# Two empty turns removed from VectorE's streams in a WKV-7 recurrence

### What does this kernel compute?

```python
def wkv7_step(state, inp):
    r, w, k, v, a, b = inp
    sa = jnp.einsum('...ij,...j->...i', state, a)
    state = (state * w[..., None, :] + sa[..., :, None] * b[..., None, :]
             + v[..., :, None] * k[..., None, :])
    y = jnp.einsum('...ij,...j->...i', state, r)
    return state, y
...
    y_sum = y[0] + jnp.flip(y[1], axis=1)
    out = layer_norm_3(y_sum, lnx_g.reshape(C_HEADS, C_HEAD_DIM),
                     lnx_b.reshape(C_HEADS, C_HEAD_DIM), GN_EPS)
```

### Which lines change?

Two empty steps go. In the body the "y own" addition comes in step 11 of its stream instead of step 12 (counted from 0); in the chain the addition of "rw y" comes in step 12 instead of step 13. In VectorE's inverse stream step 11 is L976, step 12 the copies L981 and step 13 L988; TensorE computes "rw y own" (L3105) in step 12 of its body stream, behind step 12 of the inverse. Within a turn the streams go in the order chain, inverse, body, head, tail.

```diff
@@ dve_rw_body
         dve_rw_picked(v, i, 3)
         yield
-        yield
         if d == 1:
             v.wait_ge(*at("mm", "rw y own", i))
             v.wait_ge(*at("out", "rw y own", i - 1))
             v.tt(Y4(ft), Y4(ft), bank("rw y own", i), ADD).then_inc(v.inc(s, "out", "rw y own", i), 1)
```

### What does the profiler show before the change?

How to read it: one execution, slowest core, us unless ns; L and a number is a source line. 1 busy time by engine, 2 the same in 40 slices (tenths; PEclk the granted TensorE clock), 3 DMA queues, 4 the chain that set the end, 5 groups by cost and what they waited for, 6 DMA issues and landing times.

```text
span 4674.6 us, 66069 instructions
## 1 busy us (share of the span) xinstructions
PE 4411.9 (94%) x28828; PEld 3260.3 (70%) x28828; DVE 2557.2 (55%) x4444; ACT 808.4 (17%) x1453; POOL 171.2 (4%) x280
## 2 busy tenths in 40 slices
PE   8999998999998999799999999998999988999999
PEld 7887445577786888456555558885888777777644
DVE  5674877354545446555244336655656538888501
ACT  0001012221022000221222110001100014444210
POOL 0000000010000000000000000000000003222100
PEclk9998998999999999899999999998999999999999
DMA  7532543104222222111211122212222210000021
GB/s 245 174 108 55 72 65 59 28 2 91 90 89 64 91 82 90 46 45 45 64 37 42 40 72 86 86 64 90 88 73 83 81 41 2 3 3 3 29 94 45
DMA packets 284960, 311.77 MB, mean 67 GB/s; under 512 B 7168, under 2 KB 277632, under 8 KB 281600
## 3 DMA queue, kind: packets, MB, share of 16 engines
q1 hardware_dynamic: 284672, 307.55, 22.7%
HBM read 305.43 MB, written 2.10 MB: 66 GB/s over the span
## 4 chain that ended last, share of the span: by engine, by line
PE 50%; DVE 4%; ACT 1%; issue 1%; DMA 0%; DVEq 0%; ACTq 0%; SPq 0%
PE ps L375 20%; PE ps L299 14%; PE ps L2258 1%; PE ps L3062 1%; PE ps L344 1%; PE ps L861 1%; PE ps L846 1%; PE ps L877 1%; PE ps L1978 1%; PE ps L2798 1%; PE ps L1967 1%; PE ps L498 1%; PE ps L2982 0%; PE ps L3362 0%; DVE tmp L3005 0%
## 5 line engine op out<-in xcount | busy, mean ns | idle before, releaser
L299 PE MATMUL ps<-main,w 128*128 128x512 f32 (+1 forms) x2832 | 1245.0, 596 | 22.3 <-DMA w<-in_ffn_wg 12.3
L375 PE MATMUL ps<-main 128*128 128x256 f32 x5136 | 1139.2, 379 | 0.0
L375 PEld LDWEIGHTS ps<-main 128*128 128x128 f32 x5136 | 975.5, 190 | 133.1
L299 PEld LDWEIGHTS ps<-main,w 128*128 128x128 f32 x2832 | 542.0, 195 | 645.8 <-issue 616.7
L375 PE MATMUL ps<-main,w 128*128 128x256 f32 x3872 | 866.1, 380 | 6.6 <-DMA w<-in_w_in 5.2
L375 PEld LDWEIGHTS ps<-main,w 128*128 128x128 f32 x3872 | 737.3, 191 | 111.3 <-DMA w<-in_w_in 5.4
L462 DVE TENSOR_TENSOR main<-main,ps 128x512 f32<-128x512 f32 x164 | 112.8, 688 | 415.4 <-PE ps L375 415.1
L689 DVE SCALAR_TENSOR_TENSOR main<-main,params_sb 128x512 f32<-128x512 f32 x256 | 192.5, 752 | 9.1
L414 ACT COPY main<-ps 128x256 f32<-128x256 f32 x98 | 36.5, 372 | 891.4 <-PE ps L375 891.4
L459 DVE TENSOR_TENSOR main<-main,ps 128x512 f32<-128x512 f32 x98 | 67.3, 686 | 205.8 <-PE ps L375 203.1
L467 DVE TENSOR_TENSOR main<-main,ps 128x512 f32<-128x512 f32 x164 | 112.7, 687 | 77.3 <-PE ps L375 75.7
(11 more groups left out here) (460 smaller groups left out, 4735.1 us busy)
## 6 DMA issues: line engine op xcount, KB each, us to landing
w<-in_w_in SPq DMA_DIRECT2D x58, 1024.0 KB, 6.5
w<-in_e_w_in SPq DMA_DIRECT2D x28, 1024.0 KB, 5.0
main<-in_ada_w SPq DMA_DIRECT2D x24, 1024.0 KB, 5.0
w<-in_ffn_wg SPq DMA_DIRECT2D x22, 1024.0 KB, 6.4
w<-in_ffn_wu SPq DMA_DIRECT2D x22, 1024.0 KB, 6.3
w<-in_o_w_in SPq DMA_DIRECT2D x20, 1024.0 KB, 5.4
w<-in_ffn_wd SPq DMA_DIRECT2D x16, 1024.0 KB, 5.3
w<-in_w_up SPq DMA_DIRECT2D x16, 1024.0 KB, 5.6
```

The lines of the kernel that those rows point to most:

```text
L299: i = pe.mm(PS[b][:, 0:n], wv[:, k, f * 128:(f + 1) * 128], g.X(kg + k), start=kg + k == 0, stop=kg + k == g.nk - 1)
L375: t = pe.mm(PS[b][:, 256 * half:256 * half + 256], weight[:, m, :], x(m), start=m == 0, stop=m == n - 1)
```

### What were the times without the change?

| | before |
|---|---|
| time, median of 3 | 4671.23 us (4671.1 to 4676.43) |
| profiled execution, its own time | 4676.43 us |
| its span | 4674.6 us |
| granted TensorE clock, mean | 0.966 |
| TensorE busy | 4411.9 us (94%) |
| VectorE busy | 2557.2 us (55%) |
| WKV stage, 3880 to 3920 us: PE / DVE busy of 40 us | 35.66 / 35.50 us |
| same, 4280 to 4320 us | 37.62 / 32.86 us |

### What did the forecast say?

It took TensorE and VectorE, feeding each other in program order without slack at a WKV round's end, as the bound. Seven rounds at 2.1 us plus 1.4 us gave 16 us more: 4687 us, range 4680 to 4692.

### What happened to the run time?

New time over old: 1.0067, so slower.

| | before | after |
|---|---|---|
| time, median | 4671.42 us | 4704.06 us (4703.19 to 4705.2) |
| ratio | | 1.0067, 95% interval 1.005 to 1.0085 |
| span of the profiled execution | 4674.6 us | 4703.3 us |
| TensorE busy | 4411.9 us | 4425.1 us |
| span less TensorE busy | 262.7 us | 278.2 us |

The kernel is 32.6 us slower. The two profiled executions lie 28.7 us apart, since that of before took 4676.43 us, 5 us above its median. Of these 28.7 us, 15.5 are idle time of TensorE (278.2 - 262.7) and 13.2 are busy time (4425.1 - 4411.9), though the work is the same.

What follows compares the result with a forecast made beforehand.

Steps and rivals of the forecast that it cites:

- L981 would come behind both additions in odd rounds: VectorE, end of odd WKV rounds: L981 follows L3273 (0.61 us) and L3441 (0.71 us), starting about 4316.89, ending 4317.77.
- L917 would start 2.4 us later: TensorE, end of an odd WKV round: L917 starts at about 4317.9 instead of 4315.45, once L981 is done.
- the wait costs 16 us in sum: Odd WKV rounds: 2.1 us lost in each of seven, about 1.4 us in the first, which has no L3441; 16 us.
- TensorE then goes on at its former pace: TensorE behind the wait: 0.62 us for L917 and 1.0 us for L2993, so L3344 starts at about 4319.5, not 4317.46.
- the additions moved in even rounds cost nothing: Even WKV rounds: only L3441 moves ahead of L981, its 0.68 us inside 1.45 us of VectorE idle; nothing gained at L988.
- the delay might be absorbed: Later waits in the round absorb it; L3441 gives back 0.3 us in eight odd rounds; about 4669 us; within 0.2%: 0.13.

### Why the prediction named the right wait and half of its price

The main cause: the change puts VectorE's copies L981, on which TensorE's matmuls L917 wait at the end of a round, behind the "y own" addition, which itself waits for TensorE (L3105), and behind the "rw y" addition. TensorE then stands idle ahead of L917 in eight rounds, 18.2 us in all, and each time its clock falls from 2.4 to 1.2 GHz, in five rounds at once and in three within 1.7 us. The kernel is 32.6 us slower; in the profiled executions the recurrence is 31.2 us longer, of which 15.3 are idle time of TensorE and 15.9 are busy time for the same matmuls.

- That L981 would come behind both additions in odd rounds: right. In the round looked at it starts at 4338.49, right behind them, and TensorE idles 2.34 us ahead of L917.
- That L917 would start 2.4 us later: right. Counted from the start of L3105, TensorE's matmuls for "y own", it comes after 3.43 us instead of 1.02.
- That the wait costs 16 us in sum: near in size. TensorE's idle time grew by 15.5 us over the span; with matmuls put into the wait, which keep the clock up, 17.5 us are idle or filled.
- That TensorE then goes on at its former pace, 0.62 us for L917 and 1.0 us for L2993 until the next: wrong, and this is the step that failed. In the round looked at they measured 1.05 and 1.76 us from start to start, the granted clock of the stretch was 0.51, and the first chain product behind them (L3344, after the change L3343) came 3.2 us late (6.24 us after the start of L3105 instead of 3.03), not 2.1. The sum had a term for the wait and none for the clock behind it, which cost 15.9 us in the stage. With matmuls of no use put into the wait, the pace was 0.61 and 0.93 us again, and the kernel took 4692.52 us instead of 4704.06. This missing term put the result 12 us above the range of 4680 to 4692. The Trainium skill, "TensorE: Matmul & The Clock Gate", Part 1 (The HAM clock gate), says that a gate lets all or half of the clock's pulses through, depending on how busy the engine has lately been. The trace agrees: a granted clock of 0.51 behind the idle time, 1.00 where most of the same time was filled.
- That the additions moved in even rounds cost nothing: right for the wait of TensorE; the 0.68 us lie ahead of L981, which still waits 0.85 us for TensorE.
- That the delay might be absorbed, with 0.3 us gained in each odd round: the rival fell. With the chain's step alone removed, TensorE's 0.30 us wait for L988 went, but the time was spent again in a wait of 0.53 us further on, and the kernel took 4680.44 us against 4671.46, not less. With the change as a whole, 15.3 us of idle time stay in the stage: the delay is not absorbed.

The two steps act on each other. With the body's empty step alone removed the kernel took 4689.36 us, with waits of 1.75 us behind which the clock fell in two of eight rounds. With the chain's step as well the wait is 2.34 us in seven rounds and 1.75 in the first, and the clock fell behind all eight. With the chain's empty step alone removed, the kernel was 9.0 us slower without any wait ahead of L917; in the profiled execution TensorE's busy time in the stage was 5.8 us above before and its idle time 2.1 below, so this loss is slow matmuls. Why the clock falls more often there is not shown.

### What carries over to other kernels?

A turn of an interleaved program is a place in an engine's order: before an instruction that waits for another engine is moved ahead, look at what stands behind it and who waits for that. An instruction that must wait belongs behind the copies that release the engine it waits for. Where TensorE gets a new wait in a dense stretch, price the wait and then also the matmuls behind it at half the clock; how often it falls has to be measured, as it did behind every wait of 2.34 us here and behind two of eight of 1.75. The waits of the profile show only the first part, and busy time that grows for the same work shows the second. Compare it over the stretch that the change touches: over the whole span it grew by 13.2 us here, in the stage by 15.9.

### What did the runs show of the hardware?

Short idle times of TensorE were followed by the lower clock: behind 2.34 us it fell in seven of seven rounds of the changed kernel, and behind 1.75 us in its one such round and, with the body's step alone, in two of eight. Shorter waits were followed by it only at times: a wait of 1.00 us that came behind one of 0.53, in three of six rounds with the chain's step alone and in one of six with the added matmuls or with the body's step alone, and one of 1.08 us in one of six rounds before the change. In the changed kernel the clock cost as much as the idle time itself: 15.9 us of busy time in the stage beside 15.3 us of idle time. Thirty added matmul instructions, 15.0 us of work in the waits, lowered the time by 11.5 us.
